# Chunk steps of a delta rule reordered, its group norm split in three, row multiplies moved to GpSimd, keys made two heads at a time

**Profile.** How to read it: one execution, slowest core, us unless ns; L and a number is a source line. 1 busy time by engine, 2 the same in 40 slices (tenths; PEclk the granted TensorE clock), 3 DMA queues, 4 the chain that set the end, 5 groups by cost and what they waited for, 6 DMA issues and landing times.

```text
span 2315.1 us, 36955 instructions
## 1 busy us (share of the span) xinstructions
PE 2206.6 (95%) x14975; PEld 1885.6 (81%) x14975; DVE 1134.8 (49%) x1547; ACT 945.2 (41%) x1193; POOL 117.1 (5%) x175
## 2 busy tenths in 40 slices
PE   7998999999999998989999999999999999999994
PEld 6875988888888776567787878788889999999994
DVE  3267543323254487565788888888882000000001
ACT  4247432222142465462667676777771000000001
POOL 6102000000000000000000000000101000000000
PEclk9999999999999999999999999999999999999997
DMA  6320232242322000102999999999989769768663
GB/s 203 115 73 20 73 110 91 91 150 82 100 81 79 20 3 3 56 19 83 357 357 364 369 350 378 347 386 349 378 301 322 250 225 316 250 224 269 222 227 103
DMA packets 262112, 451.10 MB, mean 195 GB/s; under 512 B 8359, under 2 KB 148494, under 8 KB 261854
## 3 DMA queue, kind: packets, MB, share of 16 engines
q1 hardware_dynamic: 257216, 435.73, 54.2%
q0 software_dynamic: 4576, 13.41, 2.3%
q10 hardware_dynamic: 190, 0.05, 0.0%
HBM read 436.63 MB, written 12.52 MB: 194 GB/s over the span
## 4 chain that ended last, share of the span: by engine, by line
PE 87%; DVE 6%; ACT 4%; issue 1%; DMA 1%; ACTq 0%; POOLq 0%; SPq 0%; DVEq 0%; POOL 0%
PE bank L717 83%; PE bank L720 3%; DVE arena L2224 1%; DVE w_low L2224 1%; ACT w_high L2141 1%; DVE slot L2224 1%; ACT arena L1719 0%; ACT arena L1820 0%; ACT arena L1728 0%; DMA xs<-sum_rows_d 0%; DMA sum_rows_d<-arena,idx_now 0%; ACT arena L1696 0%; ACT w_high L1664 0%; DMA vec_rows<-in_b_norm_w_dram 0%; DVE arena L2983 0%
## 5 line engine op out<-in xcount | busy, mean ns | idle before, releaser
L2224 DVE TENSOR_TENSOR w_low<-slot,w_high 128x2048 fp32r<-128x2048 f32 x172 | 393.7, 2292 | 310.8 <-ACT w_high L1664 249.7
L717 PE MATMUL bank<-arena 128*128 128x144 f32 (+6 forms) x2672 | 342.3, 298 | 6.9 <-DVE small L2383 2.5
L717 PEld LDWEIGHTS bank<-arena 128*128 128x128 f32 (+4 forms) x2672 | 309.9, 182 | 24.6 <-issue 13.1
L2224 DVE TENSOR_TENSOR arena<-arena,bank 128x512 f32<-128x512 f32 (+2 forms) x99 | 58.7, 593 | 519.6 <-PE bank L717 519.6
L717 PE MATMUL bank<-arena,slot 128*128 128x144 f32 (+4 forms) x2368 | 304.2, 299 | 4.7 <-issue 2.5
L717 PEld LDWEIGHTS bank<-arena,slot 128*128 128x128 f32 (+2 forms) x2368 | 280.8, 182 | 23.6 <-issue 16.9
L2224 DVE TENSOR_TENSOR w_low<-arena,w_high 128x2048 fp32r<-128x2048 f32 x105 | 239.5, 2289 | 24.5 <-ACT w_high L2141 23.9
L717 PE MATMUL bank<-w_high,xg_high 128*128 128x512 f32 x560 | 225.4, 403 | 7.1 <-DVE w_low L2224 5.1
L2141 ACT ACTIVATE w_high<-slot 128x2048 fp32r<-128x2048 f32 x108 | 206.2, 1915 | 61.9 <-PE bank L717 38.0
L2141 ACT ACTIVATE w_high<-arena 128x2048 fp32r<-128x2048 f32 x105 | 201.0, 1920 | 59.3 <-PE bank L717 59.3
L1664 ACT ACTIVATE w_high<-slot 128x2048 fp32r<-128x2048 f32 x64 | 122.3, 1911 | 238.5 <-PE bank L717 238.5
(11 more groups left out here) (375 smaller groups left out, 3163.0 us busy)
## 6 DMA issues: line engine op xcount, KB each, us to landing
slot<-in_moe_w_up_dram SPq DMA_DIRECT2D x86, 1024.0 KB, 6.9
arena<-in_moe_w_gate_dram SPq DMA_DIRECT2D x78, 1024.0 KB, 6.9
arena<-in_moe_w_down_dram SPq DMA_DIRECT2D x64, 1024.0 KB, 5.6
slot<-in_moe_w_down_dram SPq DMA_DIRECT2D x48, 1024.0 KB, 5.6
slot<-in_moe_w_gate_dram SPq DMA_DIRECT2D x34, 1024.0 KB, 5.1
arena<-in_moe_w_up_dram SPq DMA_DIRECT2D x26, 1024.0 KB, 5.5
slot<-in_e_w_in_dram SPq DMA_DIRECT2D x12, 1024.0 KB, 5.9
slot<-in_ff_w_gate_dram SPq DMA_DIRECT2D x11, 1024.0 KB, 5.4
```

The costliest lines, as they stand in the source:

```text
L717: return pe.matmul(o, lhsT, rhs, start=start, stop=True, skip_group_check=True)
L2224: return dve.tensor_tensor(o, a, b, op)
```

**Old kernel.**

| what | value |
|---|---|
| measured, median of three | 2319.15 us |
| profiled execution: its time, its span | 2317.09 us, 2315.1 us |
| PE, DVE, ACT, POOL busy over the span | 2206.6, 1134.8, 945.2, 117.1 us |
| from 825 to 864 us (a whole tile): PE, DVE, ACT, POOL busy | 35.18, 30.46, 23.91, 0.00 us |
| granted TensorE clock there, DMA share there | 0.96, 0.01 |

**Reference program.**

```python
def step(S, inp):                       # rwkv7_time_mix, per head, 64 x 64 state
    r_t, w_t, k_t, v_t, kk_t, a_t = inp
    sa = jnp.einsum("bhvk,bhk->bhv", S, -kk_t)
    S = S * w_t[:, :, None, :] + sa[..., None] * (kk_t * a_t)[:, :, None, :] + v_t[..., None] * k_t[:, :, None, :]
    return S, jnp.einsum("bhvk,bhk->bhv", S, r_t)
...
y = (y - mean) * lax.rsqrt(var + C_GN_EPS)     # group norm over each head
y = (y * ln_w + ln_b + bonus) * g
...
# latent_attention
q = (rmsnorm(q_down, q_norm) @ w_uq)...
kv = (rmsnorm(kv_down, kv_norm) @ w_ukv).reshape(b, L, D_HEADS, D_NOPE + D_VDIM)
k_nope, v = kv[..., :D_NOPE], kv[..., D_NOPE:]
```

**Change tried.**

- Chunk steps: both chunks' kh by v, ak by v and ab by SA are issued together, heads outside and chunks inside. Only wt by the state, SA, bh by SA and the state's sum go chunk by chunk. The ak, ab products and the sums to y stand at the tile's end, for both chunks. The new state's banks are the two that the inverse's products used; wt by the state and r by the state no longer share a bank. The last tile's two value products leave the chunk steps and stand after them.
- Group norm: `centred_square` becomes `centred` (before the tile's first mask), `squared` (after the masks) and `variance` (within round 0); ScalarE's root moves to round 1.
- Rows: for tiles 1 to 3 the products bt, kt, bh, kh go from VectorE to GpSimd, and the latent attention's eight row scalings too. On VectorE `b` is made ahead of `al`.
- Keys: two heads share a bank, in its lower and upper 64 rows, their products in turns.

```diff
+            if upto >= 4:
+                for t in range(1, NT):
+                    name, count = scaled_rows(t, 1)
+                    pool.wait_ge(sem(name), count)
+                    pool.wait_ge(sem("exp_ready"), 4 * t + 4)
...
+                    for o, i, e in (("bt", "b", "Eni"), ("kt", "k", "Eni"), (f"bh{t % 2}", "b", "Erev"), (f"kh{t % 2}", "k", "Erev")):
+                        pool.tensor_tensor(R[o], R[i], R[e], ALU.mult).then_inc(sem("row_scaled"), 1)
+            if upto >= 5:
+                for t in range(NT):
...
+                    for i, cols in ((168, slice(0, Q_RANK)), (172, slice(Q_RANK, Q_RANK + KV_RANK))):
+                        rows = qkvr[:, t, cols]
+                        pool.tensor_tensor(rows, rows, small[:, i + t:i + t + 1].to_broadcast([P, cols.stop - cols.start]), ALU.mult)\
+                            .then_inc(sem("qkvn_ready"), 1)
...
-                    by_feature(slab, slice(P * h, P * h + HD), kvnT, b[0:HD, :], 2).then_inc(sem("ukv_full"), 1)
+                    for k in range(2):
+                        for h in (2 * pair, 2 * pair + 1):
+                            m = mm(b[quad(h % 2), :], slab[:, k, P * h:P * h + HD], kvnT[:, k, :], k == 0)
+                    m.then_inc(sem("ukv_full"), 1)
...
+                    weights_by_state(0)
+                    scaled, count = scaled_rows(t, 5)
+                    pe.wait_ge(sem(scaled), count)
+                    for h in range(HEADS):
+                        for c in range(2):
+                            mm(acc[c][quad(h % 2), HD * (h // 2):HD * (h // 2 + 1)], at(f"kh{t % 2}")(h, c), at(f"v{t % 2}")(h, c), h < 2)
+                    keys_by_corrected(0)
+                    yr_banks = banks_of_chunks("y_stored")
+                    rows_by_state(0)
+                    weights_by_state(1)
+                    rows_by_state(1)
...
+                    for h in range(HEADS):
+                        for c in range(2):
+                            mm(acc[2 + c][quad(c), HD * h:HD * (h + 1)], F["ak"][quad(c), h, CHUNK:], at(f"v{t % 2}")(h, c), h == 0)
+                    keys_by_corrected(1)
+                    for h in range(HEADS):
+                        for c in range(2):
+                            m = mm(acc[2 + c][quad(c), HD * h:HD * (h + 1)], F["ab"][quad(c), h, CHUNK:], at("SA")(h, c), False)
+                            if h == HEADS - 1:
+                                m.then_inc(sem("yc_full"), 1)
...
-                def centred_square(t):
+                def centred(t):
...
+                def squared(t):
                     step(tt(R["tmp"], R["y"], R["y"], ALU.mult))
+
+                def variance(t):
...
-                        if t + 1 < NT:
-                            prepare(t + 1, 3 + c)
+                        if c == 1:
+                            faded_state(n)
                         dve.wait_ge(sem("state_full"), n + 1)
```

More of the change, by code:

```diff
@@ L111 @@
     "kpe_full": ("dt_full", 1), "rkv_ready": ("x_tok_ready", 4), "wa_sum": ("cb_ready", 8),
+    "row_scaled": ("decay_ready", 4 * HEADS),
 }
@@ L116, in total, with scaled_rows @@
     return count + COUNTS_ON.get(name, (name, 0))[1]
+def scaled_rows(t, i):
+    if t == 0 or i < 2:
+        return "scaled_ready", i + 1 + (2 * t + 4 if t else 0)
+    return "row_scaled", total("row_scaled", 4 * (t - 1) + i - 1)
 def weight_order():
@@ L665, in _ @@
                                    channel_multiplier=-1).then_inc(sem("seg_masked"), 1)
+            if upto >= 4:
[3 more added lines that the diff above has]
+                    pool.wait_ge(sem("exp_ready"), 4 * t + 4)
+                    pool.wait_ge(sem("ft_full"), total("ft_full", 4 * t))
+                    if t >= 2:
+                        pool.wait_ge(sem("state_full"), 2 * t - 2)
+                    for o, i, e in (("bt", "b", "Eni"), ("kt", "k", "Eni"), (f"bh{t % 2}", "b", "Erev"), (f"kh{t % 2}", "k", "Erev")):
+                        pool.tensor_tensor(R[o], R[i], R[e], ALU.mult).then_inc(sem("row_scaled"), 1)
+            if upto >= 5:
+                for t in range(NT):
+                    if t == 0:
+                        pool.wait_ge(sem("mla_rstd"), 1)
+                    for i, cols in ((168, slice(0, Q_RANK)), (172, slice(Q_RANK, Q_RANK + KV_RANK))):
+                        rows = qkvr[:, t, cols]
+                        pool.tensor_tensor(rows, rows, small[:, i + t:i + t + 1].to_broadcast([P, cols.stop - cols.start]), ALU.mult)\
+                            .then_inc(sem("qkvn_ready"), 1)
             if upto >= 6:
@@ L1165, in latent_rows @@
                 def latent_rows():
-                    pe.wait_ge(sem("qkvn_ready"), NT)
+                    pe.wait_ge(sem("qkvn_ready"), 2 * NT)
                     for k in range(5):
@@ L1188, in values, with keys @@
                     by_token(kvnT, t, vals, b[:, :].rearrange("p (h n) -> p h n", n=HD), 2).then_inc(sem("ukv_full"), 1)
-                def keys(h):
+                def keys(pair):
                     slab = slab_once("ukv", 1024, 2)
-                    b, former = tile("kn_stored", h + 1)
+                    b, former = tile("kn_stored", 2 * pair + 2)
+                    bank["kn_stored", 2 * pair + 1] = b
                     pe.wait_ge(*former)
-                    by_feature(slab, slice(P * h, P * h + HD), kvnT, b[0:HD, :], 2).then_inc(sem("ukv_full"), 1)
+                    for k in range(2):
+                        for h in (2 * pair, 2 * pair + 1):
+                            m = mm(b[quad(h % 2), :], slab[:, k, P * h:P * h + HD], kvnT[:, k, :], k == 0)
+                    m.then_inc(sem("ukv_full"), 1)
                 decay_and_rate(0)
@@ L1242, in _ @@
                     pe.wait_ge(sem("ft_ready"), 4 * t + 4)
+                    if t:
+                        pe.wait_ge(sem("y_added"), 2 * t)
                     pe.wait_ge(sem("exp_ready"), 4 * t + 4)
@@ L1269, in _ @@
                             pe.wait_ge(sem("inv_ready"), t + 1)
+                            pe.wait_ge(sem("state_ready"), 2 * t + 1)
                         else:
@@ L1350, in _, with banks_of_chunks @@
                         values(1)
-                    pe.wait_ge(sem("z_ready"), 4 * t + 4)
-                    pe.wait_ge(sem("scaled_ready"), 6 * t + 6)
+                    def banks_of_chunks(name):
+                        opened = []
+                        for par in range(2):
+                            b, former = tile(name, 4 * t + par + 3)
+                            pe.wait_ge(*former)
+                            opened.append(b)
+                            bank[name, 4 * t + par + 1] = b
+                        return opened
@@ L1354, in _, with weights_by_state @@
+                    sa_banks = banks_of_chunks("sa_ready")
                     for c in range(2):
[L1355 to L1359, removed]
+                        bank["state_ready", 2 * t + c + 2] = acc[c]
+                    def weights_by_state(c):
+                        pe.wait_ge(sem("state_ready"), 2 * t + c + 1)
                         for pair in range(4):
-                            for par, b in enumerate(two):
-                                mm(b[quad(c), HD * pair:HD * (pair + 1)], F["wt"][quad(par), pair, quad(c)],
-                                   S[quad(par), pair, :], pair == 0)
@@ L1364, in _ @@
[L1364 to L1367, removed]
+                            for par, b in enumerate(sa_banks):
+                                m = mm(b[quad(c), HD * pair:HD * (pair + 1)], F["wt"][quad(par), pair, quad(c)],
+                                       state[c][quad(par), pair, :], pair == 0)
@@ L1376, in _ @@
[L1376 to L1380, removed]
-                        m.then_inc(sem("state_full"), 1)
-                        for h in range(HEADS):
-                            m = mm(by[quad(c), HD * h:HD * (h + 1)], F["ab"][quad(c), h, CHUNK:], at("SA")(h, c), False)
@@ L1384, in _, with rows_by_state @@
[L1384 to L1387, removed]
+                    def rows_by_state(c):
+                        for pair in range(4):
+                            for par, b in enumerate(yr_banks):
+                                mm(b[quad(c), HD * pair:HD * (pair + 1)], F["ar"][quad(par), pair, c, CHUNK:],
+                                   state[c][quad(par), pair, :], pair == 0)
@@ new lines, in keys_by_corrected @@
+                    def keys_by_corrected(c):
+                        pe.wait_ge(sem("sa_ready"), 4 * t + 2 * c + 2)
+                        for h in range(HEADS):
+                            m = mm(acc[c][quad(h % 2), HD * (h // 2):HD * (h // 2 + 1)], at(f"bh{t % 2}")(h, c), at("SA")(h, c), False)
+                        m.then_inc(sem("state_full"), 1)
+                    pe.wait_ge(sem("z_ready"), 4 * t + 3)
+                    weights_by_state(0)
+                    scaled, count = scaled_rows(t, 5)
@@ new lines, in _ @@
+                    pe.wait_ge(sem(scaled), count)
```

(75 more changed lines are left out.)

11 lines of the change are left out of this document (2 added, 9 removed).

**Forecast.** A tile was taken as one chain through TensorE, VectorE and ScalarE, with DMA idle. Savings of 2.7 + 6.4 + 2.9 + 5.5 made 17.5 us, later roots cost back about 0.6, leaving 2302 us, range 2295 to 2310.

**Outcome.** Change in run time: -0.59%.

The changed kernel took 2304.83 us (median of four, 2302.9 to 2305.8) beside 2319.4 us for the kernel before in the same session: a ratio of 0.9941, with a 95% interval of 0.9929 to 0.9952, or 14 us less.

A forecast was written before the change was run, and what follows sets the result against it.

The forecast's parts named there:

- Chunk steps joined: Each tile's chunk steps: a shorter chain than TensorE's before takes 1.6 us off each of four tiles, 6.4 in all.
- Tile starts: Start of a tile: with squares and variance later, the first mask starts as scores end, 0.9 us in three tiles.
- The later root: ScalarE's root in the group norm, taken later: costs back about 0.6 us.
- Four row products a tile to GpSimd: Chunk steps: 1.3 us pairs leave VectorE's gap between SA and the state's sum; GpSimd makes four in 4.5 us.
- Latent attention's row scalings to GpSimd: Third tile's chain, and last tile ahead of the row transposes: 1.4 and about 1.5 us off, 2.9 together.
- Latent attention's keys two heads at a time: Sixteen key matmuls, 13.95 us: pairs nearly halve them, 7 us less; the last y's norm keeps about 5.5 of that.
- The way to a slower kernel: GpSimd's multiplies slow overlapping VectorE work, 5 us a tile over three tiles, keys do not overlap: about 2324 us; slower 0.03.

**Why the prediction was right in sum and wrong in its largest term.**

The prediction was 2302 us, in 2295 to 2310; the kernel took 2304.83. That the sum came out is in part luck: too much for the joined chunk steps and too little for the work taken from VectorE nearly cancelled, and the clock, for which it had no term, gave and took at different places. **The main cause of the 14 us is not the joined chunk steps, which the prediction made its largest term, but the work taken from VectorE around them and the paired keys.** With every part of the change but the join (each step issued for both chunks of a tile together) the kernel took 2310.31 us, a ratio of 0.9956 to before, 10 of the 14 us; with the join alone it took 2321.67, a ratio of 1.0017, 4 us more than before. What follows from putting one part back is uncertain by 3.5 to 5 us in the times, so the two smallest costs, 3.2 and 3.5 us, rest on the trace.

- **Chunk steps joined: 1.6 us in each of four tiles, 6.4 in all. Wrong.** In the second tile, where the clock held, the chain came out as counted: the joined order ends 4.73 us after SA (the corrected rows, which VectorE makes for each chunk) instead of 6.21, and 1.5 us were won. But the prediction did not count that TensorE, alone on the chain there in the kernel before, now waits for SA (2.15 us in the first tile, 1.40 in the second), which VectorE makes only after preparing the next tile. In the first tile TensorE ran at a mean clock of 0.72 after the wait (818 to 824 us), with the old order at 1.00, and the join lost 0.7 us. With the old order put back the kernel took 3.5 us more, 3.2 as summed over one execution, half of what was predicted. With the join alone both sums to y and the whole norm stood on VectorE ahead of the next tile's first mask, and the tiles were 1.1 to 2.3 us longer than before.
- **Tile starts: the group norm's squares and variance moved behind the masks, 0.9 us in three tiles. Right in mechanism, too small.** The 2.7 us measured 6.3 when the norm was put back whole. In the new order both sums to y fall to the tile's end, 1.4 us on VectorE, so the norm behind them would be wholly on the chain: 1.3 to 2.2 us a tile, and 1.5 more ahead of the latent rows, where TensorE then ran at a mean clock of 0.59 (912 to 916 us). This term and that of the chunk steps could not be added as if each stood by itself. The later root, predicted to cost 0.6 us, stands on the second tile's chain with 0.1.
- **Four row products a tile to GpSimd: early enough, and out of the gap after SA. Right, and small where it was looked for.** GpSimd took 5.07 us for four (4.5 predicted). With the products back on VectorE the first two tiles were 0.3 us longer each; the third was 4.5 us longer, because GpSimd's latent scalings then ran beside VectorE's preparation.
- **Latent attention's row scalings to GpSimd: 1.4 us in the third tile, 1.5 in the last. Near in size for the last tile, not in mechanism.** The way to the latent rows is 2.2 us shorter. But in the kernel before TensorE waited only 0.71 us for the scalings there, and about 1.4 of the 2.2 us is the clock, 0.72 from 910 to 916 us before and 1.00 after. What the third tile gained by them is not read apart: put back on VectorE they cost 11.4 us, but most of that is a collision, in which 0.35 us became 1.2 beside GpSimd's products.
- **Latent attention's keys two heads at a time: 7 us less on TensorE, 5.5 kept. Right, with a cost behind it.** The sixteen matmuls took 7.09 us instead of 13.95, and with the keys undone the last stretch was 5.17 us longer. Of that 3.2 us showed in the kernel's time. TensorE, which now idles ahead of attention, ran attention's start at a mean clock of 0.57 (966 to 974 us), and there some 1.3 us of what had been won went back.
- **The clock: no term.** What the kernel before lost to the lower level in the first round of the second tile's inversion (1.0 us) and ahead of the latent rows (1.4) came back; the changed kernel lost 1.5 us in its first tile's chunk steps (5.03 us where the second tile took 3.48) and the 1.3 at attention's start.
- **The way to a slower kernel: GpSimd's multiplies slow VectorE.** It happens: the state's fading took 1.47 us instead of 0.42. In the changed kernel nearly all of it falls where VectorE would have waited for TensorE anyway; at the third tile's end the latent scalings cost the chain about 0.25 us.

The five parts, each undone by itself, cost 3.2, 5.3, 11.4, 6.3 and 3.5 us, 29.7 together, twice what the change brought. They are not shares of 14: some put VectorE back in TensorE's way, and each brings collisions with GpSimd or stretches at the lower clock of its own. How the gain splits among the norm and the two moves to GpSimd, with those side effects taken out, stays open.

**What to carry to other kernels.**

Where a chain runs through one busy engine, look for the engine that stands right behind it before a shorter order is priced by the first: here the same reordering lost 4 us alone and gained some 3 us, as read from one execution, once VectorE's work was off the way. When work moves to GpSimd, check which VectorE instructions will run beside it: here those with two operands in SBUF could pay (the state's fading 1.47 us instead of 0.42), and so did scalings of an SBUF tile by a column (1.23 instead of 0.35), while SA, with an operand in PSUM, took its usual time. And a gap opened in TensorE's work can cost more than its length: after a wait of 2.15 us the products behind it ran at a mean clock of 0.72 and took 5.03 us instead of 3.48.

**What the runs showed of the hardware that was not expected.**

- The same instructions up to the same point ran the second tile's chunk steps at a clock of 1.00 in the changed kernel (856 to 862 us) and at 0.66 in the one with its keys undone (858 to 863 us), each after TensorE had waited 1.4 us for SA; the tile took 36.45 and 38.00 us. Within one execution of the kernel before, too, the first round of the inversion ran at 0.66 in the second tile (832 to 837 us) and at 1.00 in the third (871 to 876 us), each after a wait of 1.94 us. So a difference of 1.5 us between two profiles need not come from the edit; what decides is not shown, as each kernel was profiled once.
- VectorE's scalings by a column, 0.35 us for 128x256, took 1.23 and 1.24 us beside GpSimd's products of about 1.3 us each; the products themselves took 5.24 us for four instead of 5.07. It is not always VectorE that pays: with the chunk steps in the old order the state's fading in the second tile took its 0.41 us, and the GpSimd product beside it 1.63 us instead of 1.26.
